# Hybrid decoder trunk on eight cores: tiles of 512 tokens in steps of one channel chunk, one convolution tap on ScalarE, output-projection blocks read back from DRAM

### What is the reference?

```python
def rg_lru(x, w_a, b_a, w_x, b_x, lam):
    r = sigmoid(block_diag_linear(x, w_a, b_a))      # 8 heads of 128
    i = sigmoid(block_diag_linear(x, w_x, b_x))
    log_a = -8.0 * r * softplus(-lam)
    a = exp(log_a)
    u = sqrt(-expm1(2.0 * log_a)) * (i * x)
    return scan(h[t] = a[t] * h[t-1] + u[t])         # along the tokens

def reference(x, p, ...):
    h = rmsnorm(x, norm_g)
    xa, ga, xb, gb, ma, mb = split(h @ w_in, [1024, 1024, 512, 512, 1024, 1024])
    xa = causal_depthwise_conv(xa, conv_w, conv_b)   # 4 taps
    ya = rg_lru(xa, ...) * silu(ga)
    # windows 2, 4, 8, 16 for four groups of 128 channels: mean - x, then a 128x128 linear
    yb = multiscale_pool(xb, pool_w, pool_scale) * silu(gb)
    merged = sigmoid(ma) * (ya @ w_proj_lru) + sigmoid(mb) * (yb @ w_proj_pool)
    x = x + merged @ w_out
    gate = sigmoid(rmsnorm(x, ple_norm_g) @ w_ple_gate)
    x = x + gate * (p @ w_ple_proj)
    return rmsnorm(x, final_g)
```

### What was edited?

A tile has 512 tokens instead of 256, and a step handles one channel chunk instead of two. There are still 64 steps, and a PSUM bank holds 1x512 values. An operation that went over two chunks of 256 columns in two instructions, each with its own per-channel constants, is one instruction over 512 columns; a matmul streams 512 columns for one load of weights. The merge lags 11 steps, and the pairs are gone. The own tap of the convolution (the token's own weight, with the bias) is computed by ScalarE from PSUM, and VectorE adds the three others, between its other work. `xs` and `thg` have one buffer instead of two, `hT` three instead of four, `ya` and `yb` two instead of three. The blocks of the two output projections no longer stay in SBUF: three buffers hold one block each, and after the first tile a block is read back in every step from a bf16 copy in DRAM (`scr_wp`). For the first tile, `x` and its transpose are loaded into twelve places at once. The second stage is the same.

```diff
-T = 256
+T = 512
 NT = NSEQ * SEQ // T
-NQ = 4 * NT
-MLAG = 7
+NQ = 8 * NT
+MLAG = 11
...
+    m_scr = dt("m_scr", [NT, 8, 128, T], BF16).ap()
+    scr_wp = dt("scr_wp", [8, 128, 12, 128], BF16).ap()
...
-        w_pl = sb("w_pl_sb", [128, 8, 8, 128], BF16)
-        w_pp = sb("w_pp_sb", [128, 8, 4, 128], BF16)
-        hT = [sb("hT%d" % i, [128, 8, T], BF16) for i in range(4)]
-        ya = [sb("ya%d" % i, [128, 8, T], BF16) for i in range(3)]
-        yb = [sb("yb%d" % i, [128, 4, T], BF16) for i in range(3)]
-        tha = sb("tha", [128, 2, T], F32)
-        thb = sb("thb", [128, 2, T], F32)
-        mT = [sb("mT%d" % i, [128, 2, T], BF16) for i in range(2)]
+        w_p = [sb("w_p%d" % i, [128, 12, 128], BF16) for i in range(3)]
+        hT = [sb("hT%d" % i, [128, 8, T], BF16) for i in range(3)]
+        ya = [sb("ya%d" % i, [128, 8, T], BF16) for i in range(2)]
+        yb = [sb("yb%d" % i, [128, 4, T], BF16) for i in range(2)]
+        tha = sb("tha", [128, T], F32)
+        thb = sb("thb", [128, T], F32)
+        mT = [sb("mT%d" % i, [128, T], BF16) for i in range(2)]
...
-            xT = [sb1("xT%d" % i, [128, 2, T], F32) for i in range(3)]
+            xT = [sb1("xT%d" % i, [128, T], F32) for i in range(4)]
...
-            xs = [sb1("xs%d" % i, [128, 2, T + 3], F32) for i in range(2)]
-            xcb = [sb1("xcb%d" % i, [128, 2, T], BF16) for i in range(2)]
-            bx4 = sb1("bx", [128, 4, 2, T], F32)
-            bx = [bx4[:, i] for i in range(4)]
-            ba = [sb1("ba%d" % i, [128, 2, T], F32) for i in range(3)]
-            be = [sb1("be%d" % i, [128, 2, T], F32) for i in range(3)]
-            thi = sb1("thi", [128, 2, T], F32)
-            thg = [sb1("thg%d" % i, [128, 2, T], F32) for i in range(2)]
-            xbs = sb1("xbs", [128, 2, T + 15], F32)
-            pb2 = sb1("pb2", [128, 2, T + 15], F32)
-            pb3 = sb1("pb3", [128, 2, T + 15], F32)
-            sgb = sb1("sgb", [128, 2, T], F32)
-            diffb = sb1("diffb", [128, 2, T], BF16)
+            xs = sb1("xs", [128, T + 3], F32)
+            xcb = [sb1("xcb%d" % i, [128, T], BF16) for i in range(2)]
+            bx4 = sb1("bx", [128, 4, T], F32)
...
+            thg = sb1("thg", [128, T], F32)
...
+            xin0 = [xin[:], bx4[:, 0:2, :].rearrange("p b t -> p (b t)"), bx4[:, 2:4, :].rearrange("p b t -> p (b t)"),
+                    ba3[:, 0:2, :].rearrange("p b t -> p (b t)")]
+            xT0 = [x[:] for x in xT] + be + [thg[:]]
...
+            emptied1["xa", q] = a_c3, q + 1
...
+                def load_wp(n):
+                    filled1(e, "pp", n - 3)
+                    if n < 11:
+                        e.wait_ge(d_wps[n % 3], 16 * ((n - 3) // 3 + 1))
+                    if n < 16:
+                        e.wait_ge(d_wps[n % 8 % 3], 16 * (n % 8 // 3 + 1))
+                    e.dma_start(out=w_p[n % 3][:], in_=scr_wp[n % 8]).then_inc(d_wp[n % 3], 16)
...
+                for i in range(4):
+                    load_xin(i)
+                for i in range(8):
+                    load_xT(0, i)
+                load_xin(4)
...
+                    if 8 <= n + 2 < NQ:
+                        load_wp(n + 2)
+                    if 0 <= n + 2 < 8:
+                        store_wp(n + 2)
...
+                def load_wp(n):
+                    if n >= 3:
+                        filled1(e, "pp", n - 3)
+                        e.wait_ge(d_wps[n % 3], 16 * (n // 3))
+                    e.dma_start(out=w_p[n % 3][:], in_=w_p_d[n]).then_inc(d_wp0[n], 16)
...
-                def project(what, i, w, blk, src, nk):
+                def project(what, i, w, src, nk):
 
                     bank, full = claim1(e, what, i)
-                    for c in range(2):
-                        for k in range(nk):
-                            ins = e.matmul(bank[:, c, :], lhsT=w[:, blk + c, k, :], rhs=src[:, k, :], start=(k == 0),
-                                           stop=(k == nk - 1))
+                    for k in range(nk):
+                        ins = e.matmul(bank[:], lhsT=w[:, k, :], rhs=src[:, k, :], start=(k == 0), stop=(k == nk - 1))
                     ins.then_inc(full, 1)
...
                     if q < NQ:
-                        if q >= 2:
-                            e.wait_ge(v_cv, 8 * (q - 1))
-                            e.wait_ge(p_ha, q - 1)
+                        if q >= 1:
+                            e.wait_ge(v_cv, 3 * q)
+                            e.wait_ge(p_ha, q)
                         bank = filled1(e, "xa", q)
-                        e.activation(out=xs[q % 2][:, :, 3:T + 3], in_=bank[:], func=AF.Copy).then_inc(a_xs, 1)
+                        e.activation(out=xs[:, 3:T + 3], in_=bank[:], func=AF.Copy).then_inc(a_xs, 1)
+                        if q >= 4:
+                            e.wait_ge(v_sc, q - 3)
+
+                        e.activation(out=bx[q % 4], in_=bank[:], func=AF.Identity, scale=col(CW + 24 + s),
+                                     bias=col(CB + s)).then_inc(a_c3, 1)
...
+                    def conv(tap):
+
+                        e.wait_ge(v_cv if tap else a_c3, 3 * q + tap if tap else q + 1)
+                        e.scalar_tensor_tensor(out=bx[q % 4], in0=xs[:, tap:tap + T], scalar=col(CW + tap * 8 + s), in1=bx[q % 4],
+                                               op0=ALU.mult, op1=ALU.add).then_inc(v_cv, 1)
...
+                    if 0 <= n < NQ:
+                        e.wait_ge(v_ma, n + 1)
+                        e.wait_ge(v_mb, n + 1)
+                        if n >= 2:
+                            e.wait_ge(d_m[n % 2], 16 * (n // 2))
+                        e.tensor_tensor(out=mT[n % 2][:], in0=tha[:], in1=thb[:], op=ALU.add).then_inc(v_m, 1)
+                    if 0 <= p < NQ:
+                        e.wait_ge(a_sq, p + 1)
+                        e.wait_ge(v_xi, p + 1)
+                        e.scalar_tensor_tensor(out=bx[p % 4], in0=bx[p % 4], scalar=0.5, in1=be[p % 3], op0=ALU.mult,
+                                               op1=ALU.mult).then_inc(v_u, 1)
                     if q < NQ:
-                        s, x, y = q % 4, xs[q % 2], bx[q % 4]
                         e.wait_ge(p_xs, q + 1)
                         e.wait_ge(a_xs, q + 1)
-                        if q == 0:
-                            e.wait_ge(v_cst, 2)
-                        if q >= 4:
-                            e.wait_ge(v_sc, 2 * (q - 4) + 2)
-                        for c in range(2):
-                            e.tensor_scalar(out=y[:, c, :], in0=x[:, c, 0:T], scalar1=col(CW + 2 * s + c),
-                                            scalar2=col(CB + 2 * s + c), op0=ALU.mult, op1=ALU.add).then_inc(v_cv, 1)
-                        for tap in range(1, 4):
-                            for c in range(2):
-                                e.wait_ge(v_cv, 8 * q + 2 * tap + c - 1)
-                                e.scalar_tensor_tensor(out=y[:, c, :], in0=x[:, c, tap:tap + T],
-                                                       scalar=col(CW + tap * 8 + 2 * s + c), in1=y[:, c, :], op0=ALU.mult,
-                                                       op1=ALU.add).then_inc(v_cv, 1)
-                    jh = (q + 2) // 4
-                    if q % 4 in (2, 3) and 1 <= jh < NT:
-                        if jh >= 4 and q % 4 == 2:
-                            filled1(e, "mb", 4 * (jh - 4) + 3)
-                        for i in ((0, 1) if q % 4 == 2 else (2, 3)):
-                            norm(jh, i)
-                    p = q - GLAG
+                        conv(0)
                     if 0 <= p < NQ:
-                        sp, seq = p % 4, (p // 4) % NSEQ
-                        e.wait_ge(a_sq, p + 1)
-                        e.wait_ge(v_xi, p + 1)
-                        e.scalar_tensor_tensor(out=bx[p % 4], in0=bx[p % 4], scalar=0.5, in1=be[p % 3][:], op0=ALU.mult,
-                                               op1=ALU.mult).then_inc(v_u, 1)
                         e.wait_ge(v_u, p + 1)
-                        e.wait_ge(a_a, 2 * p + 2)
-                        if p >= 8:
-                            e.wait_ge(p_ca, p - 7)
-                        for c in range(2):
-                            e.tensor_tensor_scan(out=be[p % 3][:, c, :], data0=ba[p % 3][:, c, :], data1=bx[p % 4][:, c, :],
-                                                 initial=carry[:, seq, 2 * sp + c:2 * sp + c + 1], op0=ALU.mult,
-                                                 op1=ALU.add).then_inc(v_sc, 1)
+                        e.wait_ge(a_a, p + 1)
+                        if p >= 16:
+                            e.wait_ge(p_ca, p - 15)
+                        e.tensor_tensor_scan(out=be[p % 3], data0=ba[p % 3], data1=bx[p % 4],
+                                             initial=carry[:, seq, p % 8:p % 8 + 1], op0=ALU.mult, op1=ALU.add).then_inc(v_sc, 1)
+                    if q < NQ:
+                        conv(1)
+                    if 0 <= p < NQ:
```

(123 more changed lines are left out.)

425 lines of the change are left out of this document (184 added, 241 removed).

### What did one profiled run look like?

The page is one execution under the profiler, slowest core; times in us unless marked ns, Lnnn a source line. Parts: engine busy times, 40 slices in busy tenths (PEclk is TensorE's granted clock), DMA queues, the critical chain, the costliest instruction groups (busy, mean ns, idle before and its releaser), DMA issues.

```text
span 1169.8 us, 27132 instructions; the slowest of 8 cores (1159.1 to 1169.8 us)
## 1 busy us (share of the span) xinstructions
PE 1059.7 (91%) x8448; PEld 822.5 (70%) x8448; DVE 966.2 (83%) x1675; ACT 708.5 (61%) x1268; POOL 397.9 (34%) x680
## 2 busy tenths in 40 slices
PE   1676889979999999999999999999997999999994
PEld 1455777868888888888888888888884444444442
DVE  1799966869999999999999999999843777877775
ACT  1677745546667777667776677766612555555553
POOL 4755512222334333334333343332201333333432
PEclk9888999989999999999999999999998999999998
DMA  9999182260221202112021211100065455455541
GB/s 192 186 192 185 45 131 51 38 127 20 80 62 42 73 19 79 61 43 75 20 77 35 68 61 36 55 20 15 15 196 181 132 173 164 159 170 171 170 153 75
DMA packets 54558, 112.55 MB, mean 96 GB/s; under 512 B 5120, under 2 KB 26752, under 8 KB 54016
## 3 DMA queue, kind: packets, MB, share of 16 engines
q1 hardware_dynamic: 41424, 89.67, 23.4%
q0 software_dynamic: 12848, 21.11, 12.9%
q10 hardware_dynamic: 144, 0.04, 0.0%
HBM read 106.73 MB, written 29.88 MB: 117 GB/s over the span
## 4 chain that ended last, share of the span: by engine, by line
PE 52%; DVE 20%; issue 14%; DMA 8%; ACT 3%; POOL 2%; DVEq 1%; ACTq 0%; POOLq 0%; SPq 0%
PE ps L542 37%; PE qs L652 5%; PE qs L638 5%; DMA w_f_sb<-w_in 3%; DVE hT L821 3%; DMA m_scr<-mT 2%; DVE bx L893 2%; DMA xin<-x 2%; DVE be L914 2%; DVE th L975 1%; DVE bx L888 1%; PE qs L659 1%; DVE bx L957 1%; DVE xr L966 1%; ACT junk L809 1%
## 5 line engine op out<-in xcount | busy, mean ns | idle before, releaser
L542 PE MATMUL ps<-hT,w_f_sb 128*128 128x256 bf16 x3072 | 377.9, 278 | 31.4 <-DVE hT L821 22.0
L542 PEld LDWEIGHTS ps<-hT,w_f_sb 128*128 128x128 bf16 x3072 | 306.1, 100 | 74.5 <-issue 33.8
L542 PE MATMUL ps<-hT,w_m_sb 128*128 128x256 bf16 x2048 | 235.8, 273 | 11.6 <-DVE sgb L877 11.6
L542 PEld LDWEIGHTS ps<-hT,w_m_sb 128*128 128x128 bf16 x2048 | 199.5, 98 | 37.6 <-issue 14.6
L893 DVE SCALAR_TENSOR_TENSOR bx<-xs,cst,bx 128x256 f32<-128x256 f32 x384 | 188.2, 555 | 0.3
L495 POOL TENSOR_SCALAR be<-be 128x512 f32<-128x512 f32 x64 | 76.2, 1190 | 189.5 <-ACT be L749 188.9
L542 PE MATMUL ps<-ya,w_pl_sb 128*128 128x256 bf16 x1024 | 123.3, 274 | 2.1 <-DVE thg L919 2.1
L652 PE MATMUL qs<-w_pg_sb,x1nT 128*128 128x512 bf16 x512 | 120.9, 379 | 2.6 <-ACT x1nT L797 2.6
L638 PE MATMUL qs<-w_out_sb,mI 128*128 128x512 bf16 x512 | 117.2, 383 | 1.8 <-DVE thb L856 1.3
L404 POOL TENSOR_SCALAR stat<-stat 128x1 f32<-128x1 f32 (+1 forms) x80 | 42.1, 527 | 214.4 <-ACT x1n L802 148.6
L542 PEld LDWEIGHTS ps<-ya,w_pl_sb 128*128 128x128 bf16 x1024 | 100.5, 98 | 14.4 <-issue 2.4
(11 more groups left out here) (94 smaller groups left out, 1700.5 us busy)
## 6 DMA issues: line engine op xcount, KB each, us to landing
xT<-xT SPq DMA_DIRECT2D x64, 256.0 KB, 5.1
xr<-x SPq DMA_DIRECT2D x32, 512.0 KB, 4.1
y<-xr SPq DMA_DIRECT2D x32, 512.0 KB, 2.6
xin<-x SPq DMA_DIRECT2D x31, 512.0 KB, 3.9
m_scr<-mT SPq DMA_DIRECT2D x64, 128.0 KB, 1.7
mI<-m_scr SPq DMA_DIRECT2D x16, 512.0 KB, 5.1
w_f_sb<-w_in POOLq DMA_DIRECT2D x12, 512.0 KB, 30.7
w_m_sb<-w_in POOLq DMA_DIRECT2D x8, 512.0 KB, 48.5
```

The source lines that it names most:

```text
L542: ins = e.matmul(bank[:, c, :], lhsT=w[:, blk + c, k, :], rhs=src[:, k, :], start=(k == 0), stop=(k == nk - 1))
```

### What were the times without the change?

| | before |
|---|---|
| time, median of 3 runs | 1170.05 us (1169.68 to 1171.07) |
| profiled execution, slowest core | span 1169.8 us (cores 1159.1 to 1169.8) |
| TensorE matmul busy | 1059.7 us (91%), 8448 instructions |
| TensorE weight load busy | 822.5 us (70%) |
| VectorE busy | 966.2 us (83%), 1675 instructions |
| ScalarE busy | 708.5 us (61%), 1268 instructions |
| GpSimd busy | 397.9 us (34%), 680 instructions |
| chain that ended last, by engine | PE 52%, DVE 20%, issue 14%, DMA 8%, ACT 3%, POOL 2% |

### What happened to the run time?

The kernel now needs 4.8% more time.

The changed kernel is slower: 1227.87 us median of 4 runs (1225.99 to 1228.22), against 1170.56 us for the kernel before (4 runs). The ratio is 1.0479, with a 95% interval of 1.0464 to 1.0494: 57 us more, where 49 us less were forecast. Times are compared between executions at the usual clock only; the profile of the kernel of experiment 1 is of an execution in which the cores of one die ran at a lower clock (1185.72 us), so only waits are read from it, and these are alike on the cores of the other die.

The account below looks back on a forecast made before the run. The prediction took TensorE to set the pace mid-kernel, with VectorE right behind. Savings of 28 us (columns), 15 us (waits) and 5 us (start) summed to 48 us, some at risk; it expected 1121 us, range 1096 to 1152.

Parts of the forecast that it names:

- The sum had only waits that go: TensorE's waits for VectorE, from 200 us on: lighter VectorE steps should mostly remove them, some 15 us together.
- Matmuls of 512 columns save 3.7%, 28 us: First stage, TensorE: half as many matmuls of 512 columns save 0.45 us of a 12.3 us step, about 28 us.
- VectorE falls from 11.7 us a step to 9: VectorE's steps: losing the first tap saves 1.4 us, three longer taps for six 0.8, norm, scan and pooling outputs 0.3.
- The start gains 5 us net: First 150 us: lighter steps give back some 15 us, doubled activations delay the first matmul about 10 us.
- The reload of the projection blocks is off the path: Projection blocks read back each step: 0.4 MB, under 35 GB/s beside the 54 GB/s now moved, off the path.
- The strongest way to end slower is the single buffers, with a step of 12.7 us, and a longer fill of 15 us: Rival: single-buffered convolution input and gate set the ScalarE-VectorE loop, and the fill lengthens: about 1205 us; chance of slower 0.10.

Follow-up runs that it names:

- experiment 1: Changed kernel with TensorE's small matmul group for the next tile's row norms, and ScalarE's copy, moved to the end of step 4: 1173.42 us, ratio to before 1.0011.

### Why was the prediction wrong?

The kernel became 57 us slower because the change moved GpSimd's preparation of the row norms into the same step in which TensorE needs them at once. TensorE stopped for it at each of the seven changes of tile, 10.8 us at the first and 6.4 to 6.6 us at each of the others, 50 us together, and restarted at a lower clock (granted 0.50, that is 1.2 GHz, in the 4 us behind the stop at 608 us). Moving the consuming matmuls to the end of that step, with all else of the change kept, brought the kernel from 1227.87 us to 1173.42 us, level with the kernel before (ratio 1.0011). The converse holds too: moving GpSimd's preparation into the consuming step in the kernel before made that kernel 41 us slower (ratio 1.0349). That is the main cause, shown from both sides.

**The sum had only waits that go.** This step failed. The forecast took the waits of TensorE in the old trace (12 us of idle time from 200 to 350 us, 3.7 us in each 150 us after it), said that lighter VectorE steps would take some 15 us of them away, and put new waits at nothing without a reason. A list of old waits holds no wait that the new order creates. Both halves were in the part of the diff that adapts the steps; first GpSimd's call, then TensorE's, from four steps a tile to eight:

```diff
-                    if s == 1 and j + 1 < NT:
+                    if s == 4 and j + 1 < NT:
                         rstd_diag(j + 1)
...
-                    if s == 2 and j + 1 < NT:
+                    if s == 4 and j + 1 < NT:
                         spread_rstd(j + 1)
```

The rows to price it were in the old trace. GpSimd's chain took 3.8 us there (399.17 to 402.96 us) and began after the work of the step before; four diagonals instead of two make it longer, 5.0 us (603.00 to 608.02 us).

The waits that were counted did go, once the new stops were out of the way. With the small group moved to the end of its step and the last two chunks normalised early, TensorE was idle 7.6 us from 150 to 800 us, where it was 29.4 us before. Before, then the kernel without the two stops (stretch, its length, busy TensorE, weight loads, VectorE, ScalarE, GpSimd, clock, DMA share, GB/s):

```profile
150.00:800.00 650.00, 620.61 (x5604) 548.82 (x5603) 588.93 (x1067) 435.04 (x803) 212.42 (x371) 0.99 0.22 58
150.00:800.00 650.00, 642.44 (x2948) 291.10 (x2947) 515.76 (x720) 469.26 (x744) 248.00 (x379) 0.99 0.34 89
```

**A second stop at the change of tile.** It also stands in no list of old waits: the last normalised chunks come at the end of VectorE's step 7, and TensorE opens the next step with them. It waited 2.1 to 3.1 us there in the changed kernel, in four of the six tiles from 229 us on with a lower clock behind it. With these chunks written early as well, the kernel took 1155.79 us (ratio 0.9866).

**Matmuls of 512 columns save 3.7%, 28 us.** The direction was right, the term too large by three. The cost of a column was taken in the first stage from the whole stretch, 150 us for 1334 matmuls, but in the second from the busy time, 149.49 us for 799, of which 36 of 512 columns come to 8 of 128 (with 150 us the quotient is 0.425 ns, not the 0.423 used). So 3.7 us of idle time entered as a cost of columns, and in part once more as waits. From busy time on both sides it is 0.4285 against 0.423 ns, 1.3%. Starts of groups give it cleanly, first before, then after:

```profile
403.26 3.66 PE L542 MATMUL ps<-hT,w_m_sb 128*128 128x256 bf16 x32
406.75 1.91 PE L542 MATMUL ps<-hT,w_f_sb 128*128 128x256 bf16 x16
```

```profile
593.79 3.62 PE L554 MATMUL ps<-hT,w_m_sb 128*128 128x512 bf16 x16
597.24 1.89 PE L554 MATMUL ps<-hT,w_f_sb 128*128 128x512 bf16 x8
```

Before, 32 matmuls of 256 columns take 3.49 us, 109.1 ns each, so 218.1 ns for 512 columns; after, 16 of 512 columns take 3.45 us, 215.6 ns each. That is 2.5 ns for each of some 3,500 matmuls, 9 us in all, 1.2%. By the Trainium skill (TensorE: Matmul & The Clock Gate, the section "Wait — 56ns, not 53.3ns?") a warm matmul costs its columns at 2.4 GHz and a fixed 2.5 ns; both spacings agree with that.

**VectorE falls from 11.7 us a step to 9.** It fell to about 9.6 us (118.53 of 150 us, with steps of 12.1 us, in the kernel without the two stops). The mechanism was right and the term nearly so; a convolution pass cost 0.84 us (112.3 us for 133, in the changed kernel) instead of the 0.69 used. How much of the 22 us of idle time that went is due to it was tried for one part only, the own tap of the convolution. With it back on VectorE, which then was busy 127.26 of 150 us, the kernel without the stops took 1154.11 us (ratio 0.9843 against 0.9866), the same within the intervals. TensorE was idle 12.3 us from 150 to 800 us there, 5 us more, which the time does not show.

**The start gains 5 us net.** It lost. The first projection matmul starts at 39.89 us instead of 25.55 us, 14 us later, not 10, because the last of the doubled inputs is normalised at 38.89 us. And lighter steps gave little back. In the first 150 us TensorE is busy 68.48 us, against 92.45 us before, and loads 262 blocks of weights for 512 columns each, against 703 for 256: 46,000 fewer columns, at 215.6 ns for 512 about 19 us of its work. A part of this is the first stop of 10.8 us. In the kernel without the two ordering stops TensorE is busy 78.12 us there, still 14 us less than before:

```profile
0.00:150.00 150.00, 92.45 (x702) 74.05 (x703) 114.27 (x256) 91.63 (x168) 82.67 (x129) 0.90 0.84 156
0.00:150.00 150.00, 78.12 (x290) 32.71 (x291) 81.29 (x143) 85.83 (x136) 63.28 (x108) 0.91 0.81 162
```

What else holds the first steps, where most of that kernel's 34.7 us of waits for the convolved input lie, stays open. Two input buffers did not shorten it (39.8 us of such waits).

**The reload of the projection blocks is off the path.** Right: without it the kernel took 1225.66 us instead of 1227.87.

**The strongest way to end slower is the single buffers, with a step of 12.7 us, and a longer fill of 15 us.** The sign of the result was the rival's, its main mechanism wasn't. The full steps between the stops last 11.65 us (623.97 to 635.62 us) and 12.11 us (635.62 to 647.73 us, with one matmul more) in turn, 11.9 us on average, not 12.7. Doubling the convolution input left the time where it was: a ratio of 0.9836 against 0.9866, with overlapping intervals; the second buffer of the gate was not tried. The longer fill came about (the 14 us of the start).

Added up, a tile of 512 tokens took 99.2 us before, 109.2 us in the changed kernel and 96.9 us with both stops removed; of these 2.3 us some 1.1 are the cheaper columns (436 matmuls a tile). Over the kernel the change without its two ordering faults is worth 15 us (1.3%), against 49 us forecast. In the two profiles TensorE is idle 14 us more in the first 150 us, 22 us less from 150 to 800 us and 1 us less behind that, and busy 6 us less. So without the two faults the direction of the forecast would have been right and its size three times too large, by the columns (28 us for 9) and the start (5 us gained for 14 lost).

### What carries over to other kernels?

When a change re-times a hand-scheduled pipeline, list every hand-over between engines, with the step and the place in the step of its producer and its consumer, before and after: a producer that moves into its consumer's step can be a new stop, and a list of old waits prices only what goes. A stop of the engine that sets the pace can cost more than its length, where the clock falls behind it (about 9.5 us for a stop of 6.44 us here), so such an engine should do the other work of its step first. Take the cost of a matmul from the starts of back-to-back groups, not from counts in a stretch, and don't count the idle time of a stretch once as cost and once as waits.

### What did the runs show of the hardware?

The granted clock did not fall after every stop of TensorE. After each of the six stops of 6.4 to 6.6 us in the changed kernel it was 0.50 to 0.56 over the next 3 to 4 us. After shorter ones the length did not decide: in the same profile it was 1.00 behind stops of 2.13 us at 229.07 us and of 2.76 us at 335.94 us, but 0.53 behind stops of 2.13 us at 552.63 and 771.05 us, and 0.58 behind 2.78 us at 662.33 us:

```profile
335.94 1.89 PE L554 MATMUL ps<-hT,w_f_sb 128*128 128x512 bf16 x8 [2.76 <-DVE hT L808]
771.05 3.42 PE L554 MATMUL ps<-hT,w_f_sb 128*128 128x512 bf16 x8 [2.13 <-DVE hT L808]
```

In the kernel before with GpSimd's diagonals made a step later, ten stops of 1.86 us (one of them 1.88) left it at 1.00 with one exception (0.85 behind the one at 693.91 us); where it stayed, sixteen matmuls of 256 columns took 1.91 us as anywhere else, and the tile grew by 1.6 us, no more than the stop. The four small fp32 matmuls, recorded as eight, took 2.04 us after a stop of 6.4 us and 1.05 us without one.

A VectorE pass of 512 fp32 columns with two SBUF operands took 0.68 us in one place and 0.84 us a pass in the convolution of the changed kernel, whose single passes spread from 0.72 to 1.75 us. The long ones lie beside GpSimd's work: of 144 convolution passes that the profile lists singly from 150 to 800 us, all 28 of over 0.9 us overlap a GpSimd pass over some 512 columns in time, and of the other 116 only 4 do. In the kernel without the two stops, 26 long ones all do, but 12 of 133 short ones do as well. No run took GpSimd's passes away, so the cause is likely and not shown. It bears on the second stop: in VectorE's step 7, while GpSimd works from 650.80 to 656.19 us and from 657.71 to 658.34 us, four passes take 5.4 us that take 2.8 us elsewhere, and the chunks that TensorE waits 2.78 us for come behind them.

```profile
652.56 1.05 DVE L871 TENSOR_TENSOR mT<-tha,thb 128x512 bf16<-128x512 f32 x1
653.53 1.53 DVE L875 SCALAR_TENSOR_TENSOR bx<-bx,be 128x512 f32<-128x512 f32 x1
654.99 1.75 DVE L841 SCALAR_TENSOR_TENSOR bx<-xs,cst,bx 128x512 f32<-128x512 f32 x1
...
657.86 1.03 DVE L841 SCALAR_TENSOR_TENSOR bx<-xs,cst,bx 128x512 f32<-128x512 f32 x1
...
660.68 1.40 DVE L808 SCALAR_TENSOR_TENSOR hT<-xT,cst,rbc 128x512 bf16<-128x512 f32 x2
```
